# A three-layer transformer block: GpSimd's normalization unpaced, a group of constants issued later, the convolution moved by a step, the latent attention interleaved anew

## The chip, the cores and the metric

The kernel runs on one core of a Trainium2 chip, in one launch. The time is the device time in microseconds (us) of that core; the median of several runs counts. A core has five engines with instruction streams of their own: TensorE (PE: matmuls, PEld: its weight loads), VectorE (DVE), ScalarE (ACT), GpSimd (POOL) and SyncE (SP). They wait for each other by semaphores only. Operands lie in SBUF, matmul results in the eight banks of PSUM.

## The reference

256 tokens of width 1024 in float32. Three blocks follow one another: a first one, then layer 0 ("even") and layer 1 ("odd") of a second model. Cut to what matters:

```python
# first block
u, q, k, v = split(rms_norm(x) @ w_in)
y = concat(pool_mixer(u, w_pool), moba_attention(q, k, v, rel_bias)) @ w_out
x = x + rms_norm(y); x = x + rms_norm(conv_ffn(rms_norm(x)))          # d_ff 2816
x = x + (p @ w_ple) * sigmoid(x @ w_ple_gate)
# layer 0
b_g, c_g, h, q, k, v = split(x @ ev_w_in)
z = c_g * h                                   # causal, width 3, 512 channels
ya = b_g * (z * w[2] + shift(z, 1) * w[1] + shift(z, 2) * w[0])
y = concat(ya, swa_sink_attention(q, k, v)) @ ev_w_out
# layer 1
gq, gk, gv, g_low, gr, c_q, c_kv, k_r = split(x @ od_w_in)
yc = rms_norm_2(gla(gq, gk, gv, g_low)) * silu(gr)
q = rope(rms_norm_2(c_q) @ w_uq); k, v = split(rms_norm_2(c_kv) @ w_ukv)   # MLA, 4 heads
yd = softmax(causal(q @ k.T * scale)) @ v
y = concat(yc, yd) @ od_w_out
# behind the mixer of each of the two layers
x = layer_norm(ALPHA * x + y); x = layer_norm(ALPHA * x + swiglu(x))
```

## The kernel before

**Weights.** All weights stream from HBM as 284 units of 128 x 1024 floats (512 KB) through eight slots (`raw`), in the order in which TensorE uses them. float32 is computed as three matmuls of rounded halves: ScalarE writes `w_hi`, the unit rounded to fp32r (`split_hi`), and VectorE writes the remainder `w_lo = raw - w_hi` (`split_lo`). Both together are called a split here. Units of projections that need their rows' mean taken off are "centred" and cost ScalarE two passes (L889, L892) and VectorE a scalar_tensor_tensor (L1228) in place of L894 and L1231. SyncE fetches a unit into a slot when the unit that was there before is split.

**Order.** The order on each engine is that of the program text, written by hand. `step()` on ScalarE and VectorE makes one split ahead and moves on by a unit; `unit_done()` on ScalarE waits until TensorE has finished the unit counted last. Between steps both engines do their other work. So a `step()` ahead of an operation keeps that operation until the split's turn has come.

**Fillers.** On TensorE, `gla_filler(c, n)` and `mix_filler(c, n)` are the chunks (24 matmuls each, 8 output chunks x 3) of the out projection for operand chunk c; they fill the time in which attention is worked on by the other engines. They wait until `mix_ready` counts n pieces of the operand. With `half=0` or 1 a filler does half of the output chunks.

**GpSimd** normalizes x for the residual (`normed_x`) during feed forward 2 and 3 (those of layers 0 and 1): four products of `y` and `rinv` (L342, 128 x 512), eight scale-and-shifts (L346, 128 x 256), then three sums (`sum_x`). `chunk_passed(j)` waits for `h_ready`, which VectorE counts once for each hidden chunk, so that each of these 15 operations comes behind another hidden chunk. `rinv` is the inverse deviation of every token, copied by VectorE just ahead of the first hidden chunk. VectorE makes a hidden chunk with L1501, L1502, L1509, L1511, L1513 (rounding) and L1514 (remainder, 128 x 256); TensorE waits for it with the down projection.

**Constants.** `late_consts` are seven tensors that are not wanted at the start: wpool 256 KB, masks 384, p 256, rope 128, gmask 512, spans 576, w_gate 33, together 2.15 MB. ScalarE issues their DMAs on its own queue in the loop of 16 steps of the first projection. TensorE waits for all seven (`late_loaded`) ahead of L611, behind the second of four token units, and GpSimd ahead of its cast of gmask (L316).

**MLA stage.** In layer 1, TensorE ends the projections of the gate `gr` (two units, L1184 on ScalarE) and of keys and values (`ukv`, L822 to L824), and between them spreads the gated linear attention's norm (`spread`). VectorE gates the result (`gla_gate(0)` and `(1)`, L1775, L1371, L1372) as the operand of the fillers. Then come two pairs of heads, 8 and 9. Each goes from TensorE's scores through VectorE's `pair_shift` (L1391), ScalarE's `pair_exp` (L968), VectorE's `pair_scale` (L1414, L1417), TensorE's `pair_turn` (transposes, L559), ScalarE's `pair_copy` (L977) and TensorE's `mla_values` to VectorE's `mla_mix`.

Of the kernel before, what the change touches and what calls it, by code (L numbers as in the profile page):

```python
# [102 lines left out]
def build(nc, d, out):  # L103
    with ExitStack() as ctx:
# [170 lines left out]
        def _(pool):  # L275
# [41 lines left out]
            def chunk_passed(j):  # L317

                if j is not None:
                    pool.wait_ge(S["h_ready"], j)  # L320

            def sum_x(j=None):

                chunk_passed(j)
                chained(pool.tensor_tensor(x_sum[:], x[:, 0:4, :], x[:, 4:8, :], ALU.add))
                chunk_passed(j and j + 1)
                chained(pool.tensor_tensor(x_sum[:, 0:2, :], x_sum[:, 0:2, :], x_sum[:, 2:4, :], ALU.add))
                pool.tensor_tensor(x_sum[:, 0, :], x_sum[:, 0, :], x_sum[:, 1, :], ALU.add).then_inc(S["x_summed"], 1)
# [8 lines left out]
            def normed_x(gain, shift, layer, scaled, j):  # L337

                pool.wait_ge(S["rinv_copied"], scaled)
                for i in range(4):  # L340
                    chunk_passed(j + 2 + i)
                    own.done(pool.tensor_tensor(pair(sq, i), pair(y, i), over(rinv[:, 0:SEQ], 2), ALU.mult))  # L342
                own.settle()
                for c in range(NCH):
                    chunk_passed(j + 6 + c)
# [4 lines left out]
                sum_x(j + 14)  # L350
# [8 lines left out]
            normed_x("ln_mix_g", "ln_mix_b", 0, 2, NFF)  # L359
# [11 lines left out]
            normed_x("ln_mix_g", "ln_mix_b", 1, 4, 2 * NFF)  # L371
# [5 lines left out]
        def _(pe):  # L377
# [433 lines left out]
            out_chunk(chunk(6, 0), mix_hi, mix_lo)  # L811
            pe.wait_ge(S["gla_copied"], 1)
            spread([(2 * h + t, 2 + h // 2, h % 2 * SEQ + t * P) for h in range(GLA_H) for t in range(2)])

            s = take()
            for h in range(MLA_H):
                w = slice(h * P, h * P + P)
                three(chunk(4 + h // 2, h % 2), w_hi[:, s, w], w_lo[:, s, w], op_hi[:, 6, :], op_lo[:, 6, :], True, True)
            pe.wait_ge(S["gr_done"], 4)
# [5 lines left out]
            given(m)  # L825

# [49 lines left out]
        def _(act):  # L876
# [341 lines left out]
        def _(dve):  # L1218
# [407 lines left out]
            for c in range(18):  # L1626
                step()
                if c == 12:
# [3 lines left out]
                if c == 13:  # L1632
# [144 lines left out]

            dve.wait_ge(S["spread_done"], stats.n)
# [25 lines left out]
            step()  # L1804
# [33 lines left out]
def stream_of(i):  # L1838
# [23 lines left out]
    parts += [np.concatenate([q[:P], q[P:]], 1)[None], gr[2:], np.concatenate(kk + vv, 1)[None],  # L1862
# [87 lines left out]
```

## Time and profile before

| | before |
|---|---|
| median of 3 runs | 943.18 us (942.22 to 943.95) |
| the profiled run's own time | 943.18 us |
| its span | 940.4 us |
| TensorE busy | 900.7 us (96%) |
| VectorE busy | 688.5 us (73%) |
| ScalarE busy | 503.2 us (54%) |
| GpSimd busy | 126.7 us (13%) |
| granted TensorE clock, mean | 0.987 |

The profile is of one execution. Its times count from the start of the span. An engine's busy share counts its instructions only, not its waits. The clock is the share of full speed (2.4 GHz) that the chip granted to TensorE. In the chain of work that ended last TensorE has 86% of the span, VectorE 6% and ScalarE 4%.

### The profile page before, as it was taken

Reading aid. Unit: us, or ns where it says so; the run is one execution under the profiler, and the core shown is the slowest. Engines: PE = TensorE matmul, PEld = TensorE weight load, DVE = VectorE, ACT = ScalarE, POOL = GpSimd, SP = SyncE. Lnnn points to the kernel's source line nnn. Section 1 sums busy time; section 2 is a strip of 40 time slices with the busy share of each in tenths; the row PEclk is TensorE's granted clock in tenths of the full one; section 3 lists DMA queues with packets and bytes.
Section 4 is the critical chain, followed back from the end, with each engine's and each line's share of the span. In section 5 each row is a group of like instructions: output and inputs, shape, how many; then the busy total and the mean of one; then the engine's idle time right before and its main releaser. Section 6 shows DMA issues by size and latency. Waiting matters only on the chain.

```text
span 940.4 us, 19410 instructions
## 1 busy us (share of the span) xinstructions
PE 900.7 (96%) x7394; PEld 880.5 (94%) x7394; DVE 688.5 (73%) x1138; ACT 503.2 (54%) x743; POOL 126.7 (13%) x80
## 2 busy tenths in 40 slices
PE   6999799999998999999999999989999999999995
PEld 5989799999998999989999999989889899999995
DVE  5975796777777865878866686778767677667667
ACT  6354443343333554867555555556377554554453
POOL 1000100000000023001232220302030023224011
PEclk9999899999998999999999999999999999999998
DMA  8953265555564455434655555543334265565531
GB/s 302 334 202 98 70 195 181 198 172 179 187 194 143 157 177 182 147 127 145 205 177 187 187 186 166 176 144 104 99 104 135 91 208 177 176 197 181 180 111 45
DMA packets 44005, 155.73 MB, mean 166 GB/s; under 512 B 5066, under 2 KB 5557, under 8 KB 43957
## 3 DMA queue, kind: packets, MB, share of 16 engines
q1 hardware_dynamic: 42192, 151.12, 49.0%
q10 hardware_dynamic: 1317, 2.35, 0.7%
q0 software_dynamic: 448, 1.59, 0.6%
q8 instruction: 34, 0.56, 0.2%
q14 instruction: 14, 0.11, 0.0%
HBM read 153.97 MB, written 1.06 MB: 165 GB/s over the span
## 4 chain that ended last, share of the span: by engine, by line
PE 86%; DVE 6%; ACT 4%; issue 2%; DMA 1%; POOL 0%; SPq 0%; ACTq 0%; DVEq 0%
PE ps L391 25%; PE ps L393 25%; PE ps L392 25%; PE ps L415 1%; PE ps L408 1%; PE ps L409 1%; PE ps L468 1%; PE ps L487 1%; DVE w_lo L1231 1%; PE ps L450 1%; PE ps L452 1%; PE ps L451 1%; PE ps L731 1%; DMA raw<-in_stream 1%; PE ps L710 1%
## 5 line engine op out<-in xcount | busy, mean ns | idle before, releaser
L391 PE MATMUL ps<-op_hi,w_hi 128*128 128x258 f32 (+1 forms) x1372 | 389.9, 284 | 0.9 <-DVE op_lo L1372 0.9
L393 PE MATMUL ps<-op_hi,w_lo 128*128 128x258 f32 (+1 forms) x1372 | 387.9, 283 | 0.0
L392 PE MATMUL ps<-op_lo,w_hi 128*128 128x258 f32 (+1 forms) x1372 | 387.0, 282 | 0.0
L1231 DVE TENSOR_TENSOR w_lo<-raw,w_hi 128x1024 fp32r<-128x1024 f32 x224 | 282.9, 1282 | 28.7 <-ACT w_hi L894 27.0
L894 ACT ACTIVATE w_hi<-raw 128x1024 fp32r<-128x1024 f32 x224 | 231.3, 1050 | 64.8 <-PE ps L393 50.4
L391 PEld LDWEIGHTS ps<-op_hi,w_hi 128*128 128x128 f32 x1372 | 259.5, 189 | 2.6 <-issue 2.3
L392 PEld LDWEIGHTS ps<-op_lo,w_hi 128*128 128x128 f32 x1372 | 260.5, 190 | 0.1
L393 PEld LDWEIGHTS ps<-op_hi,w_lo 128*128 128x128 f32 x1372 | 259.6, 189 | 0.0
L391 PE MATMUL ps<-mix_hi,w_hi 128*128 128x256 f32 x720 | 206.4, 287 | 3.9 <-DVE w_lo L1228 2.3
L392 PE MATMUL ps<-mix_lo,w_hi 128*128 128x256 f32 x720 | 203.4, 282 | 0.0
L393 PE MATMUL ps<-mix_hi,w_lo 128*128 128x256 f32 x720 | 203.4, 282 | 0.0
L391 PEld LDWEIGHTS ps<-mix_hi,w_hi 128*128 128x128 f32 x720 | 136.4, 189 | 8.2 <-issue 7.8
L392 PEld LDWEIGHTS ps<-mix_lo,w_hi 128*128 128x128 f32 x720 | 136.5, 190 | 0.1
L393 PEld LDWEIGHTS ps<-mix_hi,w_lo 128*128 128x128 f32 x720 | 136.4, 189 | 0.0
L1228 DVE SCALAR_TENSOR_TENSOR w_lo<-raw,row_mean,w_hi 128x1024 fp32r<-128x1024 f32 x60 | 86.5, 1443 | 11.2 <-ACT w_hi L892 11.2
L1012 ACT ACTIVATE proj<-proj,shift_col 128x256 f32<-128x256 f32 x44 | 22.4, 510 | 110.9 <-DVE shift_col L1502 110.9
L889 ACT ACTIVATE w_hi<-raw 128x1024 fp32r<-128x1024 f32 x60 | 63.1, 1051 | 31.2 <-PE ps L393 31.2
L892 ACT ACTIVATE w_hi<-raw,row_mean 128x1024 fp32r<-128x1024 f32 x60 | 69.2, 1153 | 1.9
L286 POOL TENSOR_TENSOR tok_rinv<-tok_var,minus_half 128x2 f32<-128x2 f32 (+2 forms) x10 | 10.6, 1059 | 423.4 <-DVE tok_var L1280 423.4
L1010 ACT ACTIVATE proj<-proj 128x256 f32<-128x256 f32 x22 | 9.2, 418 | 89.4 <-DVE proj L1498 89.4
L346 POOL TENSOR_SCALAR x<-sq,vec 128x256 f32<-128x256 f32 x16 | 39.9, 2492 | 98.4 <-DVE mix_lo L1514 98.4
L1509 DVE TENSOR_TENSOR proj<-ps,rinv 128x256 f32<-128x256 f32 x44 | 18.6, 423 | 43.9 <-PE ps L393 43.9
(243 smaller groups left out, 906.2 us busy)
## 6 DMA issues: line engine op xcount, KB each, us to landing
raw<-in_stream SPq DMA_DIRECT2D x284, 512.0 KB, 3.6
x<-in_x SPq DMA_DIRECT2D x4, 256.0 KB, 5.4
bias<-bias_rows POOLq DMA_DIRECT2D x1, 1024.0 KB, 8.1
result<-x SPq DMA_DIRECT2D x4, 256.0 KB, 2.4
spans<-in_spans ACTq DMA_DIRECT2D x1, 576.0 KB
bias<-bias_rows POOLq DMA_DIRECT2D x1, 512.0 KB, 11.1
proj<-in_gmask ACTq DMA_DIRECT2D x1, 512.0 KB
masks<-in_masks ACTq DMA_DIRECT2D x1, 384.0 KB
```

The costliest lines, as they stand in the source:

```text
L286: m = pool.tensor_tensor(tok_rinv[:, 0:n], tok_var[:, 0:n], minus_half[:, 0:n], ALU.pow)
L346: pool.tensor_scalar(x[:, c, :], sq[:, c, :], vcol(gain, layer * 8 + c), vcol(shift, layer * 8 + c), ALU.mult, ALU.add).then_inc(S["x_norm ...
L391: pe.matmul(o, wh, xh, start=start, stop=False, **kw)
L392: pe.matmul(o, wh, xl, start=False, stop=False, **kw)
L393: return pe.matmul(o, wl, xh, start=False, stop=stop, **kw)
L889: own.done(act.activation(w_hi[:, s, :], raw[:, s, :], ACT.Copy, scale=-1.0 / D, accum_out=row_mean[:, s:s + 1]))
L892: m = act.activation(w_hi[:, s, :], raw[:, s, :], ACT.Identity, bias=row_mean[:, s:s + 1])
L894: m = act.activation(w_hi[:, s, :], raw[:, s, :], ACT.Copy)
L1012: m = act.activation(gate[:, c, :], gate_n[:, c, :], ACT.Silu, bias=shift_col[:, c:c + 1])
L1228: m = dve.scalar_tensor_tensor(w_lo[:, s, :], raw[:, s, :], row_mean[:, s:s + 1], fp(w_hi[:, s, :]), ALU.add, ALU.subtract)
L1231: m = dve.tensor_tensor(w_lo[:, s, :], raw[:, s, :], fp(w_hi[:, s, :]), ALU.subtract)
L1509: chained(dve.tensor_tensor(conv[:, c, :], chunk(5 + 2 * c, 0), rinv[:, 0:SEQ], ALU.mult))
```

## The change

It has four parts.

1. **GpSimd**: `chunk_passed` is gone. `normed_x` and `sum_x` run without waits on `h_ready`, from the copy of `rinv` on.
2. **Constants**: ScalarE issues the seven DMAs of `late_consts` behind twelve steps and a `unit_done()`; before, behind seven steps.
3. **Convolution** of layer 0 on VectorE: the product z, the taps, the gate's product and the operand (`put_mix`) come one step later each.
4. **MLA stage**: the unit of keys and values is taken ahead of the second unit of `gr`, in the stream, on TensorE and on ScalarE. `pair_exp(8)` stands ahead of two splits instead of behind them. The first filler is halved around the scores of pair 8; turns and values of both pairs stand at other places among the fillers. VectorE has a `step()` ahead of the gates and shifts pair 8 between the two gates, with two steps ahead of `pair_scale(8)`.

```diff
@@ GpSimd @@
-            def normed_x(gain, shift, layer, scaled, j):
+            def normed_x(gain, shift, layer, scaled):
                 pool.wait_ge(S["rinv_copied"], scaled)
                 for i in range(4):
-                    chunk_passed(j + 2 + i)
                     own.done(pool.tensor_tensor(pair(sq, i), pair(y, i), over(rinv[:, 0:SEQ], 2), ALU.mult))
                 own.settle()
                 for c in range(NCH):
-                    chunk_passed(j + 6 + c)
                     pool.tensor_scalar(x[:, c, :], sq[:, c, :], vcol(gain, layer * 8 + c),
@@ ScalarE, first projection @@
-            for c in range(16):
-                step()
-                if c == 6:
-                    for name, ap in late_consts:
-                        act.dma_start(ap, d[name]).then_inc(S["late_loaded"], 16)
+            for c in range(12):
+                step()
+            unit_done()
+            for name, ap in late_consts:
+                act.dma_start(ap, d[name]).then_inc(S["late_loaded"], 16)
+            for _ in range(4):
+                step()
@@ VectorE, layer 0: 12, 13, 14, 15 become 13, 14, 15, 16 @@
-                if c == 12:
+                if c == 13:
                     dve.wait_ge(S["evac"], EV_EVEN + 12)
@@ TensorE, MLA @@
-            pe.wait_ge(S["mla_evac"], 1)
-            pe.wait_ge(S["rope_done"], 1)
+            pe.wait_ge(S["mla_evac"], 3)
+            gla_filler(0, 18, 0)
+            pe.wait_ge(S["gr_done"], 4)
+            mla_scores(0)
             pe.wait_ge(S["gla_normed"], 2)
-            gla_filler(0, 18)
-            pe.wait_ge(S["mla_evac"], 3)
-            mla_scores(0)
+            gla_filler(0, 18, 1)
+            mla_scores(1)
             gla_filler(1, 18)
-            mla_scores(1)
+            pair_turn(8, 18)
             gla_filler(2, 20)
-            pair_turn(8, 20)
+            mla_values(0)
             gla_filler(3, 20, 0)
-            mla_values(0)
+            pair_turn(9, 20)
             gla_filler(3, 20, 1)
-            pair_turn(9, 20)
-            mix_filler(4, 22)
             pe.wait_ge(S["mix_ready"], 22)
             mla_values(1)
+            mix_filler(4, 22)
@@ VectorE, MLA @@
+            step()
             dve.wait_ge(S["spread_done"], stats.n)
...
             gla_gate(0)
-            gla_gate(1)
-            step()
-            step()
             causal = over(masks[:, 0, :], 2)
             pair_shift(8, causal, False)
-            step()
+            gla_gate(1)
+            step()
+            step()
+            pair_scale(8, False)
             pair_shift(9, causal, False)
-            pair_scale(8, False)
             step()
             pair_scale(9, False)
+            step()
```

ScalarE in the MLA stage. `proj<-ps` is the gate's silu, `bias<-ps` are the copies of keys and values, each pair of rows `w_hi` is a centred split, `work` are the exponentials of pair 8. Before:

```order
L1184 ACTIVATE proj<-ps 128x256
L889 ACTIVATE w_hi,row_mean<-raw 128x1024
L892 ACTIVATE w_hi<-raw,row_mean 128x1024
L1188 ACTIVATE bias<-ps 64x512 x2
L1191 ACTIVATE bias<-ps 128x512 x2
L889 ACTIVATE w_hi,row_mean<-raw 128x1024
L892 ACTIVATE w_hi<-raw,row_mean 128x1024
L889 ACTIVATE w_hi,row_mean<-raw 128x1024
L892 ACTIVATE w_hi<-raw,row_mean 128x1024
L968 ACT_TABLE_LOAD
L968 ACTIVATE work,pair_stat<-work,pair_stat 128x128 x2
```

And of the change (lines are lower by five to seven):

```order
L1182 ACTIVATE bias<-ps 64x512 x2
L1185 ACTIVATE bias<-ps 128x512 x2
L882 ACTIVATE w_hi,row_mean<-raw 128x1024
L885 ACTIVATE w_hi<-raw,row_mean 128x1024
L1189 ACTIVATE proj<-ps 128x256
L961 ACT_TABLE_LOAD
L961 ACTIVATE work,pair_stat<-work,pair_stat 128x128 x2
L961 ACTIVATE work,pair_stat<-work,pair_stat 128x256 x2
L882 ACTIVATE w_hi,row_mean<-raw 128x1024
L885 ACTIVATE w_hi<-raw,row_mean 128x1024
L882 ACTIVATE w_hi,row_mean<-raw 128x1024
```

The copies stand ahead of the split that was ahead of them, and the exponentials ahead of the two splits that were ahead of them.

VectorE at the same place, from the gates on, before (`proj<-proj,vec,ps` applies the norm; `proj<-proj` is the gate's product, `op_hi` and `op_lo` the operand):

```order
L1228 SCALAR_TENSOR_TENSOR w_lo<-raw,row_mean,w_hi 128x1024
L1781 SCALAR_TENSOR_TENSOR proj<-proj,vec,ps 128x512 x2
L1775 TENSOR_TENSOR proj<-proj 128x512
L1371 CAST op_hi<-proj 128x2x256
L1372 TENSOR_TENSOR op_lo<-proj,op_hi 128x2x256
L1775 TENSOR_TENSOR proj<-proj 128x512
L1371 CAST op_hi<-proj 128x2x256
L1372 TENSOR_TENSOR op_lo<-proj,op_hi 128x2x256
L1228 SCALAR_TENSOR_TENSOR w_lo<-raw,row_mean,w_hi 128x1024 x2
L1391 ISA work,pair_stat<-ps,masks 128x128
```

And of the change, the shift of pair 8 (L1388) to its scale (L1411, L1414):

```order
L1225 SCALAR_TENSOR_TENSOR w_lo<-raw,row_mean,w_hi 128x1024 x2
L1779 SCALAR_TENSOR_TENSOR proj<-proj,vec,ps 128x512 x2
L1772 TENSOR_TENSOR proj<-proj 128x512
L1368 CAST op_hi<-proj 128x2x256
L1369 TENSOR_TENSOR op_lo<-proj,op_hi 128x2x256
L1388 ISA work,pair_stat<-ps,masks 128x128
...
L1401 TENSOR_SCALAR pair_stat<-pair_stat 128x4
L1772 TENSOR_TENSOR proj<-proj 128x512
L1368 CAST op_hi<-proj 128x2x256
L1369 TENSOR_TENSOR op_lo<-proj,op_hi 128x2x256
L1225 SCALAR_TENSOR_TENSOR w_lo<-raw,row_mean,w_hi 128x1024 x2
L1411 RECIPROCAL pair_stat<-pair_stat 128x4
```

There are two remainders ahead of the norm where one was, and two between the shift of pair 8 and its scale.

## Rows read from the trace of the kernel before

**Rows 1.** The page, part 1: busy time and share of the span.
```profile
PE 900.7 (96%) x7394; PEld 880.5 (94%) x7394; DVE 688.5 (73%) x1138; ACT 503.2 (54%) x743; POOL 126.7 (13%) x80
```

**Rows 2.** Timeline, GpSimd: start, duration, instruction, count, idle before and releaser.
```profile
601.12 6.26 POOL L334 TENSOR_TENSOR x<-x,x_sum 128x512 f32<-128x512 f32 x4 [46.71 <-ACT x_sum L953]
...
786.07 2.65 POOL L346 TENSOR_SCALAR x<-sq,vec 128x256 f32<-128x256 f32 x1 [6.45 <-DVE mix_lo L1514]
```

**Rows 3.** Timeline, VectorE in feed forward 2, beside GpSimd, in feed forward 3.
```profile
435.63 0.29 DVE L1513 CAST mix_hi<-proj 128x256 fp32r<-128x256 f32 x1
435.96 0.43 DVE L1514 TENSOR_TENSOR mix_lo<-proj,mix_hi 128x256 fp32r<-128x256 f32 x1
...
601.21 1.35 DVE L1513 CAST mix_hi<-proj 128x256 fp32r<-128x256 f32 x1
602.60 1.40 DVE L1514 TENSOR_TENSOR mix_lo<-proj,mix_hi 128x256 fp32r<-128x256 f32 x1
603.91 2.32 DVE L1228 SCALAR_TENSOR_TENSOR w_lo<-raw,row_mean,w_hi 128x1024 fp32r<-128x1024 f32 x1
...
747.96 1.28 DVE L1228 SCALAR_TENSOR_TENSOR w_lo<-raw,row_mean,w_hi 128x1024 fp32r<-128x1024 f32 x1 [0.88 <-ACT w_hi L892]
...
786.02 1.23 DVE L1231 TENSOR_TENSOR w_lo<-raw,w_hi 128x1024 fp32r<-128x1024 f32 x1
```

**Rows 4.** Timeline, TensorE at the first hidden chunks of feed forward 2 and 3.
```profile
436.49 0.36 PE L391 MATMUL ps<-mix_hi,w_hi 128*128 128x256 f32 x1
...
749.40 0.36 PE L391 MATMUL ps<-mix_hi,w_hi 128*128 128x256 f32 x1 [2.34 <-DVE w_lo L1228]
```

**Rows 5.** Timeline of the first block: the last constant's issue, and what waits for them.
```profile
31.80 0.56 ACTq L1069 DMA_DIRECT2D w_gate<-in_w_gate  x1
...
48.72 1.06 ACT L894 ACTIVATE w_hi<-raw 128x1024 fp32r<-128x1024 f32 x1 [1.79 <-PE ps L393]
49.02 2.09 POOL L316 CAST gmask<-proj 128x1024 uint8<-128x1024 f32 x1 [22.94 <-DMA w_gate<-in_w_gate]
...
54.01 0.59 PE L611 MATMUL ps<-proj,wpool 128*128 128x256 f32 x2
```

**Rows 6.** Windows: stretch, length, busy PE PEld DVE ACT POOL, clock, DMA share, GB/s.
```profile
34.00:54.00 20.00, 20.00 (x147) 18.97 (x147) 16.75 (x27) 7.43 (x7) 2.09 (x1) 1.00 0.98 375
```

**Rows 7.** Timeline of layer 0 around the convolution: VectorE, ScalarE, TensorE.
```profile
374.64 1.22 DVE L1231 TENSOR_TENSOR w_lo<-raw,w_hi 128x1024 fp32r<-128x1024 f32 x1
...
377.40 1.15 ACT L892 ACTIVATE w_hi<-raw,row_mean 128x1024 fp32r<-128x1024 f32 x1
...
380.36 1.28 DVE L1228 SCALAR_TENSOR_TENSOR w_lo<-raw,row_mean,w_hi 128x1024 fp32r<-128x1024 f32 x1
...
384.81 1.23 DVE L1372 TENSOR_TENSOR mix_lo<-sq,mix_hi 128x1024 fp32r<-128x1024 f32 x1
...
388.11 0.39 PE L391 MATMUL ps<-mix_hi,w_hi 128*128 128x256 f32 x1
```

**Rows 8.** Timeline of the MLA stage: ScalarE, TensorE, VectorE, TensorE.
```profile
697.48 0.39 ACT L1184 ACTIVATE proj<-ps 128x256 f32<-128x256 f32 x1 [0.23 <-PE ps L393]
...
698.12 2.02 PE L487 MATMUL ps<-ident,tok_rinv 128*128 128x128 f32 x16 [0.68 <-POOL tok_rinv L286]
...
700.18 1.41 DVE L1781 SCALAR_TENSOR_TENSOR proj<-proj,vec,ps 128x512 f32<-128x512 f32 x2 [1.62 <-PE ps L487]
...
703.83 0.36 PE L391 MATMUL ps<-op_hi,w_hi 128*128 128x256 f32 x1 [0.88 <-DVE op_lo L1372]
```

**Rows 9.** Groups by line, MLA stage: count, busy us, mean ns, idle before.
```profile
L968 ACT ACTIVATE work<-work,pair_stat 128x128 f32<-128x128 f32 (+1 forms) x8 | 3.5, 442 | 0.0
L1391 DVE CUSTOM_DVE_ANT_0 work<-ps,masks 128x128 f32<-128x128 f32 (+1 forms) x8 | 2.4, 354 | 1.3 <-PE ps L550 1.3
L1417 DVE TENSOR_TENSOR work<-work,pair_stat 128x256 f32<-128x256 f32 (+1 forms) x4 | 2.1, 555 | 0.1
```

**Rows 10.** Windows: a stretch at the lower granted clock.
```profile
99.60:106.30 6.70, 4.09 (x19) 3.83 (x19) 5.55 (x11) 3.52 (x8) 0.00 (x0) 0.50 0.00 0
```

More of the change, by code:

```diff
@@ L316, in _, with sum_x @@
             pool.tensor_copy(gmask[:], gmask_f).then_inc(S["pool_const"], 1)
[L317 to L324, printed above, removed]
+            def sum_x():
                 chained(pool.tensor_tensor(x_sum[:], x[:, 0:4, :], x[:, 4:8, :], ALU.add))
-                chunk_passed(j and j + 1)
                 chained(pool.tensor_tensor(x_sum[:, 0:2, :], x_sum[:, 0:2, :], x_sum[:, 2:4, :], ALU.add))
@@ L349, in normed_x @@
                 pool.wait_ge(S["x_normed"], 8 * norms[0])
-                sum_x(j + 14)
+                sum_x()
             norms = [0]
@@ L358, in _ @@
             inverse_root(4)
-            normed_x("ln_mix_g", "ln_mix_b", 0, 2, NFF)
+            normed_x("ln_mix_g", "ln_mix_b", 0, 2)
             centre_x(2)
@@ L370, in _ @@
             inverse_root(8)
-            normed_x("ln_mix_g", "ln_mix_b", 1, 4, 2 * NFF)
+            normed_x("ln_mix_g", "ln_mix_b", 1, 4)
             centre_x(4)
@@ L810, in _ @@
             token_means(4, [(2 * h, 2, [sq[:, h, :]]) for h in range(GLA_H)])
-            out_chunk(chunk(6, 0), mix_hi, mix_lo)
-            pe.wait_ge(S["gla_copied"], 1)
-            spread([(2 * h + t, 2 + h // 2, h % 2 * SEQ + t * P) for h in range(GLA_H) for t in range(2)])
             s = take()
+            pe.wait_ge(S["mla_evac"], 1)
+            pe.wait_ge(S["rope_done"], 1)
             for h in range(MLA_H):
                 w = slice(h * P, h * P + P)
-                three(chunk(4 + h // 2, h % 2), w_hi[:, s, w], w_lo[:, s, w], op_hi[:, 6, :], op_lo[:, 6, :], True, True)
-            pe.wait_ge(S["gr_done"], 4)
+                three(chunk(h // 2, h % 2), w_hi[:, s, w], w_lo[:, s, w], op_hi[:, 6, :], op_lo[:, 6, :], True, True)
+            pe.wait_ge(S["gr_done"], 3)
             for t in range(2):
@@ L825, in _ @@
             given(m)
+            pe.wait_ge(S["gla_copied"], 1)
+            spread([(2 * h + t, 2 + h // 2, h % 2 * SEQ + t * P) for h in range(GLA_H) for t in range(2)])
+            out_chunk(chunk(5, 0), mix_hi, mix_lo)
             def mla_scores(p):
@@ L1180, in _ @@
             m.then_inc(S["gla_copied"], 1)
-            for i in range(2):
-                step()
-                unit_done()
-                act.activation(proj[:, 10 + i, :], chunk(7 - i, 0), ACT.Silu).then_inc(S["gr_done"], 1)
+            step()
+            unit_done()
+            act.activation(proj[:, 10, :], chunk(7, 0), ACT.Silu).then_inc(S["gr_done"], 1)
             step()
@@ L1193, in _ @@
             step()
+            unit_done()
+            act.activation(proj[:, 11, :], chunk(5, 0), ACT.Silu).then_inc(S["gr_done"], 1)
+            pair_exp(8, False)
             step()
-            pair_exp(8, False)
             step()
@@ L1643, in _ @@
                         own.settle()
-                if c == 14:
+                if c == 15:
                     chained(dve.tensor_tensor(sq[:, 0:4, :], sq[:, 0:4, :], proj[:, 0:4, :], ALU.mult))
-                if c == 15:
+                if c == 16:
                     put_mix(0, 4, sq[:, 0:4, :])
@@ L1784, in _ @@
             gla_gate(0)
+            causal = over(masks[:, 0, :], 2)
+            pair_shift(8, causal, False)
             gla_gate(1)
@@ L1861, in stream_of @@
     vv = [ukv[:, h * 192 + 64:h * 192 + 192] for h in range(MLA_H)]
-    parts += [np.concatenate([q[:P], q[P:]], 1)[None], gr[2:], np.concatenate(kk + vv, 1)[None],
+    parts += [np.concatenate([q[:P], q[P:]], 1)[None], gr[2:3], np.concatenate(kk + vv, 1)[None], gr[3:],
               units_of(i["od_w_out_2"][0], "in"),
```

6 lines of the change are left out of this document (2 added, 4 removed).

## The prediction

> **What bounds the kernel.** TensorE is busy 96% of the span, 7394 matmuls at 0.122 us each [rows 1]. The rest, some 40 us, is all there is to win, and a change matters only where TensorE stands still, or is made to. I read the timeline of TensorE for its gaps, then that of the engine which each gap waits for. The order of work on ScalarE (rounds a weight unit, "split"), VectorE (its remainder) and TensorE is fixed by hand, so a later piece moves everything behind it on its engine. All four parts move work; none takes any away. One part gives GpSimd more to do at once, which VectorE feels; the others put a split or a transfer ahead of something that TensorE needs.
>
> **GpSimd unpaced.** The waits on `h_ready` kept its four `pair` products and eight scale-and-shifts one hidden chunk apart. Without them they start when `rinv` is copied, which is when VectorE makes the first hidden chunk, on which TensorE stands. Four such two-input operations in a row take 6.26 us [rows 2]. Beside them VectorE's rounding L1513 took 1.35 us for 0.29, L1514 1.40 for 0.43, the centred remainder L1228 2.32 for 1.28 [rows 3]: about +1.05 each. PSUM-reading operations keep their time. In feed forward 2 the hidden chunk passes L1513 and L1514 before TensorE's 436.49 [rows 4]: 1.06 + 0.97 = **+2.0**. In feed forward 3 TensorE waits 2.34 us for a remainder and goes on at 749.40 [rows 4]; L1513, L1514 and L1228 grow by 3.1, of which VectorE's 0.88 of idle ahead of L1228 [rows 3] takes one part: **+2.2**. The scale-and-shift has one tensor from SBUF. Beside the one of 2.65 us [rows 2] VectorE's remainder kept 1.23 us [rows 3], so I take nothing for these. Sum **+4.2**; from 0 (TensorE covered by something I missed) to +3.2 twice (all three operations held, no slack).
> That the two share is also in the Trainium skill, "SBUF — State Buffer", section "SBUF: two separate sides": the pair of ports that VectorE and GpSimd share is locked for a whole instruction, and the other is fully blocked. The two-input rows agree. By that rule without exception the scale-and-shifts would hold VectorE too; what that would cost is the second rival.
>
> **Constants later.** Seven transfers, 2.15 MB, are issued on ScalarE's queue; TensorE needs them ahead of 54.01 (the pooling matmuls) [rows 5]. Now they are issued behind the twelfth finished unit, in place of the split at 48.72 [rows 5]. Seven issues at about 0.5 us (the last took 0.56 [rows 5]) are 3.6 us, so the last stands at 52.3. How fast they then arrive isn't shown alone. In 34 to 54 us the DMA engines moved 375 GB/s at a share of 0.98 [rows 6]; 2.15 MB at that rate are 5.9 us. While ScalarE issues it splits nothing, no raw slot comes free, and the weight stream falls quiet, so I give the constants the whole rate from about 50.7, the middle of the issues: **56.6**, +2.6 against 54.01. The lower bound is the last issue plus 2.3 us, 54.6, **+0.6**. The upper one is how long they took before, when the stream ran beside them: from the issue at 31.80 to GpSimd's cast at 49.02 [rows 5], 17.2 us; behind 52.3 this gives 69.5, **+15.5**. I take +2.6, near the lower end, as the stream has nothing to fetch.
>
> **Convolution one step later.** TensorE wants `mix_hi` at 388.11 and had it from 384.81 + 1.23 = 386.04 [rows 7], 2.1 us ahead. Before, the taps sat behind a remainder that was ready early; now behind one that waits for ScalarE's 377.40 + 1.15 = 378.55 [rows 7]. Remainder and taps are 5.7 us (from 374.64 to 380.36 before), and from there to the operand's end 380.36 to 386.04 is another 5.7. The operand comes at 378.55 + 11.4 = 390.0: **+1.9**. From 0 (ScalarE earlier) to +3.
>
> **MLA stage.** Four moves here, costed as the stalls that they give TensorE behind its row at 703.83 [rows 8]; its own work there stays the same.
> First filler. At 697.48, when a unit's silu (0.39 for half the columns) began [rows 8], now stand the four copies of keys and values, about 0.48 each, 1.9; then comes the centred split: two passes, the second 1.15 us (as at 377.40 [rows 7]), the first about as long, 2.3, so until 701.7. VectorE has one more `step` ahead of the gates and must wait for it: its remainder, 1.28 (as at 380.36 [rows 7]), ends at 702.9, where the gate's chain began at 700.18 [rows 8]. From there to the filler it is 3.65 as before (703.83 - 700.18): 706.6, **+2.8**.
> First turn. The filler's first half (12 matmuls, 1.4), the scores 1.1: 709.1. VectorE's shift of pair 8 is 4 x 0.35 and a negation, 1.5 with its start (L1391 [rows 9]), then ScalarE's exponentials, 4 x 0.44 = 1.8 (L968 [rows 9]): 712.8. Behind them stand **two** centred splits, 4.6, until 717.4; on VectorE two `step`s stand ahead of `pair_scale(8)`, which waits for the second: remainder 1.2, scale 1.3 (two of 0.555 [rows 9] and a reciprocal), 719.8. TensorE has the other half filler, scores and one filler to do, 1.4 + 1.1 + 2.9, and is at `pair_turn(8)` at 715.0: a stall of **4.9**. Before, the splits were ahead of the exponentials and only one stood between them and the turn.
> Second turn. Shift 9 (1.5), exponentials (1.8), the copy of turn 8 (0.8), a split (2.3), its remainder (1.2) and scale 9 (1.3) are 8.9 behind 719.8: 728.7. TensorE has the filler 2, values and half a filler and gets there 2.2 early: **+2.2**. `mla_values(1)` now waits for a remainder and `put_mix`, another 0.5 to **0.7**. The sum is 2.8 + 4.9 + 2.2 + 0.7 = **+10.6**, so the out projection ends that much later. Cover: everything here lies on TensorE's path, as fillers are all it has. Bounds: +2.8 (only the first term, if splits are overtaken by nothing TensorE asks for) to +13 (each of eight hand-overs 0.3 dearer).
>
> **Clock.** After idle time before 99.6 TensorE ran at the granted clock 0.50 (1.2 GHz) for 6.7 us, in which it was 4.09 busy [rows 10]; half of 3.4 to 4 us is about 2 us lost. A stall of 5 us in the MLA stage is the likely place: **+2**, from 0 to +4 (twice).
>
> **Sum.** Profiled run 943.18, span 940.4, 2.8 around it, and that run is the median of the runs shown. 943.18 + 4.2 + 2.6 + 1.9 + 10.6 + 2 = **964.5**.
>
> **Rivals.**
> Faster: interleaving takes out two waits of TensorE, 0.68 at 698.12 (for the inverse root) and 0.88 at 703.83 [rows 8], with the restart of the matmuls behind each about 1.9. That holds if ScalarE's third split is done before the spread, by 700.0, so that `step` costs nothing; then the keys' copies are early, no stall follows, and parts one to three are hidden: 943.2 - 1.9 = **941.3**, faster by 0.2%. Against it: ScalarE's copies come at the unit's end and no sooner than 697.5, and 4.2 us of work follow. Chance 0.03. The same with its gain used up, 943: 0.03.
> Scale-and-shifts hold VectorE. Eight of 2.65 us are 21 us, over two hidden chunks of 72 matmuls (8.8 us). VectorE has three remainders, L1513 and L1514 per chunk, five operations x 1.05 = 5.3 on a load of 6.4 (73% [rows 1]): 11.7 for 8.8, +2.9 a chunk, +5.8 a stage, of which half runs into chunks made ahead: +6 for two stages, **970**. Against it: VectorE's row at 786.02 [rows 3]. Chance 0.07. This is how the lock of the Trainium skill's "SBUF — State Buffer" would show here, if it were taken for every pair of operations.
> Constants as slow as before: +15.5 in place of +2.6, **977**. Chance 0.07.
> Only the MLA stage's first term counts, as ScalarE's splits are wanted no sooner: 964.5 - 7.8 - 1 = **956**. Against it: VectorE's order puts both `step`s ahead of the scale, whatever TensorE wants. Chance 0.10.
> My forecast has the rest, 0.70.
>
> **How the numbers follow.** Unknown costs move the forecast by -6 (the lower bounds of the constants, taps and clock) to +6. The range reaches down past the weak MLA case with its own lower bounds, **951**, and up over the port case, **973**; the slow constants, the faster case and no change, 0.13, lie outside, with a little of the forecast's tails. A measurement of this kernel tells 0.2% from no change: faster 0.03, same 0.03, slower 0.94.
>
> **What would show it.** GpSimd's products in one row behind `rinv` and VectorE's L1510 and L1511 at 1.3 to 1.4 us beside them; GpSimd's cast of `gmask` at 56 to 57, TensorE waiting there; the operand of the convolution ending near 390; TensorE waiting about 4, 5 and 2 us in the MLA stage, the longest ahead of `pair_turn(8)`; clock 0.5 behind it. The prediction is wrong if VectorE keeps its short times beside GpSimd, if ScalarE issues early, or if the filler starts by 704.

## The result and the profile after

| | before | changed |
|---|---|---|
| median | 943.57 us (942.22 to 946.49, 4 runs) | 969.83 us (969.38 to 970.06, 4 runs) |
| ratio | 1 | 1.0261, 95% interval 1.0243 to 1.028 |
| span of the profiled run | 940.4 us | 967.2 us |
| mean granted TensorE clock | 0.987 | 0.979 |

The changed kernel is 26.3 us slower by the medians and 24.6 by the ratio; its 21 executions on record took from 965.8 to 970.4 us. I had forecast 21.3 (964.5, range 951 to 973). TensorE does the same 7394 matmuls, but is busy for a smaller share of a longer span. GpSimd's busy time even falls, from 126.7 [rows 1] to 94.2 us. The page, part 1, of the changed kernel:

```profile
PE 909.2 (94%) x7394; PEld 887.3 (92%) x7394; DVE 685.3 (71%) x1138; ACT 503.0 (52%) x743; POOL 94.2 (10%) x80
```

To see where the time went I took the same matmul in both timelines and subtracted its start times, from the first matmul to the last. This **lag** changes only at a few places (changes of 0.3 us and less are left out):

| place | lag goes from, to | growth | forecast |
|---|---|---|---|
| first stage, 12 to 18 us | 0.2 to 1.8 | 1.6 | none |
| wait for the constants | 1.8 to 6.1 | 4.3 | 2.6 |
| behind it, clock 0.50 | 6.1 to 8.9 | 2.8 | in the 2 of the clock |
| around 305, where the lower clock is the shorter one in the changed kernel | 9.0 to 8.2 | -0.8 | none |
| first filler of layer 0 (convolution) | 8.2 to 10.3 | 2.1 | 1.9 |
| feed forward 2, first hidden chunk | 10.1 to 12.0 | 1.9 | 2.0 |
| around 626, where only the kernel before is at the lower clock | 12.0 to 10.5 | -1.5 | none |
| MLA stage | 10.5 to 22.3 | 11.8 | 10.6 |
| feed forward 3, first hidden chunk | 22.3 to 24.3 | 1.9 | 2.2 |
| behind it, clock 0.50 | 24.3 to 26.7 | 2.5 | in the 2 of the clock |

The timeline rows that end the waits, TensorE of the changed kernel in the order of the table (start, duration, instruction, then in brackets the idle time ahead and what ended it). They answer to [rows 4, 5, 7, 8]:

```profile
60.10 1.22 PE L602 MATMUL ps<-proj,wpool 128*128 128x256 f32 x2 [4.16 <-DMA w_gate<-in_w_gate]
...
398.42 0.36 PE L382 MATMUL ps<-mix_hi,w_hi 128*128 128x256 f32 x1 [2.03 <-issue]
...
448.51 0.36 PE L382 MATMUL ps<-mix_hi,w_hi 128*128 128x256 f32 x1 [2.06 <-issue]
...
716.90 0.36 PE L382 MATMUL ps<-op_hi,w_hi 128*128 128x256 f32 x1 [3.40 <-issue]
...
731.86 0.90 PE L550 MATMUL ps<-ident,work 128*128 128x128 f32 x3 [4.64 <-DVE work L1414]
...
740.53 0.66 PE L550 MATMUL ps<-ident,work 128*128 128x128 f32 x4 [0.84 <-DVE work L1414]
...
773.65 0.55 PE L382 MATMUL ps<-mix_hi,w_hi 128*128 128x256 f32 x1 [4.27 <-DVE w_lo L1225]
```

"issue" at three of them means that the profile shows no releaser; the row of VectorE that ends right before says it: the convolution's operand (L1369) at 397.09 + 1.23 = 398.32, the hidden chunk's remainder (L1511) at 447.04 + 1.37 = 448.41, the gate's operand (L1369) at 716.11 + 0.69 = 716.80.

The windows of the changed kernel in which the clock was low (stretch, length, busy PE PEld DVE ACT POOL, clock, DMA share, GB/s), in order of time. The second is the one of [rows 10], longer here, and the third has its like in the kernel before at 301 to 308 (0.52), shorter here. The last 7 to 8 us, at 0.50 in both kernels, are left out:

```profile
59.00:66.00 7.00, 5.90 (x14) 4.71 (x15) 2.01 (x5) 0.00 (x0) 1.03 (x1) 0.51 0.56 219
106.00:117.00 11.00, 6.56 (x31) 6.21 (x32) 9.46 (x21) 4.53 (x10) 0.71 (x1) 0.53 0.03 12
311.00:315.00 4.00, 3.29 (x15) 3.29 (x16) 2.31 (x4) 0.51 (x1) 0.58 (x2) 0.57 0.01 2
717.00:722.00 5.00, 5.00 (x26) 4.70 (x27) 0.48 (x5) 0.00 (x0) 0.00 (x0) 0.66 0.00 0
731.00:735.00 4.00, 3.14 (x16) 3.14 (x17) 2.08 (x11) 1.78 (x9) 0.00 (x0) 0.57 0.45 159
772.00:780.00 8.00, 6.35 (x33) 6.38 (x33) 7.53 (x10) 4.59 (x6) 7.90 (x7) 0.57 0.46 148
```

Four of the six stretches are new: each stands behind one of the long waits. Over the span, 967.2 x 0.021 = 20.3 us of clock are lost against 940.4 x 0.013 = 12.2. That is not all lost time, as TensorE stands for a part of these stretches anyway.

GpSimd and VectorE beside each other at feed forward 3 (timeline of the changed kernel), which answer to [rows 2, 3]:

```profile
767.02 5.41 POOL L334 TENSOR_TENSOR sq<-y,rinv 128x512 f32<-128x512 f32 x4 [2.98 <-DVE rinv L1454]
772.53 8.62 POOL L337 TENSOR_SCALAR x<-sq,vec 128x256 f32<-128x256 f32 x8
...
768.63 1.26 DVE L1510 CAST mix_hi<-proj 128x256 fp32r<-128x256 f32 x1
769.93 1.37 DVE L1511 TENSOR_TENSOR mix_lo<-proj,mix_hi 128x256 fp32r<-128x256 f32 x1
771.23 2.28 DVE L1225 SCALAR_TENSOR_TENSOR w_lo<-raw,row_mean,w_hi 128x1024 fp32r<-128x1024 f32 x1
773.43 0.41 DVE L1498 TENSOR_TENSOR proj<-ps,rinv 128x256 f32<-128x256 f32 x1
773.76 0.14 DVE L1499 COPY shift_col<-ps 128x1 f32<-128x1 f32 x1
773.83 1.21 DVE L1228 TENSOR_TENSOR w_lo<-raw,w_hi 128x1024 fp32r<-128x1024 f32 x1
...
775.93 0.46 DVE L1510 CAST mix_hi<-proj 128x256 fp32r<-128x256 f32 x1
776.42 0.66 DVE L1511 TENSOR_TENSOR mix_lo<-proj,mix_hi 128x256 fp32r<-128x256 f32 x1
```

Beside the four products the rounding, its remainder and the weight's remainder (1.26, 1.37 and 2.28 us) take 0.94 to 1.0 us longer than the short ones in [rows 3]. Beside the scale-and-shifts the weight's remainder keeps its 1.21, but the next hidden chunk's rounding takes 0.46 us for 0.29 and its remainder 0.66 for 0.43: a small delay, not a hold for the whole operation.

### The profile page after: what moved, and what is told of

Read it like the earlier page. It is cut to its first block, busy times and chain, and to the rows that moved or that the text cites. A ratio compares the mean times of both kernels' runs of the same rounds, so it can differ in the third digit from the quotient of the medians.

```text
span 967.2 us, 19403 instructions
## 1 busy us (share of the span) xinstructions
PE 909.2 (94%) x7394; PEld 887.3 (92%) x7394; DVE 685.3 (71%) x1138; ACT 503.0 (52%) x743; POOL 94.2 (10%) x80
## 3 DMA queue, kind: packets, MB, share of 16 engines
HBM read 153.97 MB, written 1.06 MB: 160 GB/s over the span
## 4 chain that ended last, share of the span: by engine, by line
PE 83%; DVE 8%; ACT 5%; issue 2%; DMA 1%; POOL 0%; ACTq 0%; SPq 0%; DVEq 0%
PE ps L382 24%; PE ps L384 24%; PE ps L383 24%; PE ps L406 1%; PE ps L399 1%; DVE w_lo L1225 1%; PE ps L400 1%; ACT work L961 1%; PE ps L459 1%; PE ps L478 1%; DVE w_lo L1228 1%; DVE work L1388 1%; ACT w_hi L882 1%; PE ps L722 1%; ACT w_hi L885 1%
## 5 line engine op out<-in xcount | busy, mean ns | idle before, releaser
L1228 DVE TENSOR_TENSOR w_lo<-raw,w_hi 128x1024 fp32r<-128x1024 f32 x224 | 277.9, 1260 | 35.7 <-ACT w_hi L887 34.5
L1225 DVE SCALAR_TENSOR_TENSOR w_lo<-raw,row_mean,w_hi 128x1024 fp32r<-128x1024 f32 x60 | 80.2, 1337 | 22.5 <-ACT w_hi L885 22.4
L327 POOL TENSOR_TENSOR x<-x,x_sum 128x512 f32<-128x512 f32 x16 | 25.7, 1638 | 335.5 <-ACT x_sum L946 335.5
L286 POOL TENSOR_TENSOR tok_rinv<-tok_var,minus_half 128x2 f32<-128x2 f32 (+2 forms) x10 | 10.6, 1059 | 437.8 <-DVE tok_var L1277 437.8
```

The costliest lines, as they stand in the source:

```text
L286: m = pool.tensor_tensor(tok_rinv[:, 0:n], tok_var[:, 0:n], minus_half[:, 0:n], ALU.pow)
L327: pool.tensor_tensor(pair(x, i), pair(x, i), over(x_mean_sb, 2), ALU.subtract).then_inc(S["x_centred"], 1)
L1225: m = dve.scalar_tensor_tensor(w_lo[:, s, :], raw[:, s, :], row_mean[:, s:s + 1], fp(w_hi[:, s, :]), ALU.add, ALU.subtract)
L1228: m = dve.tensor_tensor(w_lo[:, s, :], raw[:, s, :], fp(w_hi[:, s, :]), ALU.subtract)
```

## The experiments

### Each part alone

The four parts of the diff, each applied alone to the kernel before.

```diff
@@ e_pool @@
-                    chunk_passed(j + 2 + i)
@@ e_consts @@
-                if c == 6:
+            for c in range(12):
+                step()
+            unit_done()
@@ e_conv @@
-                if c == 12:
+                if c == 13:
@@ e_mla @@
+            step()
             dve.wait_ge(S["spread_done"], stats.n)
```

Of each part a line or two are shown; its edit is the whole part.

> Only GpSimd's part of the change: normed_x and sum_x without waits on h_ready. My theory (four two-input products stand beside VectorE's first hidden chunk in feed forward 2 and 3 and cost each of its operations about 1.05 us): TensorE goes on 2.0 us later in feed forward 2 and 2.2 later in 3, and in stage 3, where TensorE already waited 2.3 us, a longer wait may bring the lower granted clock for another 2; 945.3 to 949.6. Rival (the scale-and-shifts hold VectorE too): 6 us or more on top, 955. Rival (these stages have slack): 943.2.

> Only the constants' issue behind twelve steps and unit_done. The changed kernel lost 4.4 us ahead of the pooling matmuls and 2.8 behind them at the lower clock. Theory (both belong to this part, whatever else is changed): 943.4 + 7.2 = 950.6, with a wait of 4.3 us at L611 and a clock of 0.5 behind it. Rival (the changed kernel's late start of 1.7 us is also this part's): 952.3. Rival (the price was only this high with the other parts): 946.

> Only the convolution of layer 0 one step later. Theory (mix operand late by 1.9 us, nothing given back): 945.3 to 945.6, a TensorE gap of 2 us ahead of mix_filler(0) at about 388 to 390. Rival (hidden, since attention behind it waits for VectorE anyway): 943.4.

> Only the MLA stage's part. The changed kernel's TensorE lag grew by 11.8 us from the start of the stage to its end. Theory (the whole lag is this part's own, with 4.9 us at the first turn behind two centred splits): 943.4 + 11.8 = 955.2. Rival (part of the lag came from what the other parts had already made late, as splits were behind): 950 or less.

| | median | ratio, 95% interval |
|---|---|---|
| before, same chips | 942.41 us | 1 |
| e_pool | 947.59 | 1.0058 (1.0032 to 1.0083) |
| e_consts | 947.32 | 1.0082 (1.005 to 1.0113) |
| e_conv | 944.68 | 1.002 (1.0004 to 1.0037) |
| e_mla | 956.66 | 1.0154 (1.0123 to 1.0185) |

All four cost time. By the medians they add up to 5.2 + 4.9 + 2.3 + 14.3 = 26.6 us, near the 26.3 of the whole. The ratios' excesses, 0.58 + 0.82 + 0.20 + 1.54 = 3.1%, lie somewhat above its 2.6%, within their intervals. In **e_pool** the lag grows by 1.9 us at each of the two first hidden chunks (the second from 1.1 to 3.1), and a stretch of lower clock comes behind each. The second of these can't be put down to GpSimd for sure: e_conv and e_consts9 have one at the same place (0.81 in 748 to 757), behind the 2.3 us wait that the kernel before has too. In **e_conv** the filler starts at 390.11 for the 388.11 of [rows 7], as forecast, and the median moves by 2.3 us (1.9 by the ratio). In **e_mla** the lag goes from 0.1 to 12.8 over the stage, so the stage's price is its own; the interval (+11.6 to +17.4) takes in my 955.2.

**e_consts** tells the constants' two terms apart. Its median lies nearer to the last rival's 946 than to my 950.6 (by its ratio it would be 950), but at the place the two terms are as I had them: the lag grows by 4.1 us at the wait and by 2.8 behind it. It falls again to 4.5 further on, where the stretches of lower clock around 305 and 626 are shorter than in the kernel before, or missing. Its timeline, ScalarE's first and last issue and TensorE:

```profile
48.62 0.33 ACTq L1069 DMA_DIRECT2D wpool<-in_wpool  x1
...
51.59 0.41 ACTq L1069 DMA_DIRECT2D w_gate<-in_w_gate  x1
52.10 3.90 ACT L894 ACTIVATE w_hi<-raw 128x1024 fp32r<-128x1024 f32 x4 [8.06 <-PE ps L452]
...
58.05 0.79 PE L611 MATMUL ps<-proj,wpool 128*128 128x256 f32 x1 [3.91 <-DMA w_gate<-in_w_gate]
```

The issues begin where I had put them (48.7) and are through at 52.0; the last byte landed at 57.6 by the DMA records of ScalarE's queue, whose first one started at 50.05. So 1.4 us pass from the first issue until anything moves, and then 2.2 MB take 7.5 us, some 290 GB/s. I had let them start later, at 50.7, but gave them 375 GB/s, and put the whole set at 56.6. The rest of the wait is the other side: in the changed kernel TensorE's late start moved the issues with it (first one at 50.42), so that the wait was as long there though everything was 1.8 us later.

### GpSimd: the place or the pace

Against e_pool; the call's argument and `chunk_passed` are cut here:

```diff
+            def normed_x(gain, shift, layer, scaled, j):
                 pool.wait_ge(S["rinv_copied"], scaled)
+                pool.wait_ge(S["h_ready"], j + 2)
```

> GpSimd's part alone, but normed_x waits once, until VectorE has counted the second hidden chunk; from there its four products, eight scale-and-shifts and the sums run without waits. Theory (the price is that four two-input products stand beside the first hidden chunks, where TensorE waits for VectorE; a little later the operand and the splits are ahead): within 1 us of the kernel before, 942 to 943.5. Rival (operations back to back cost the same wherever they stand, or the scale-and-shifts hold VectorE): 946 to 948, as in the run with this part alone.

Measured: 943.44 us, ratio 1.0006 (0.9985 to 1.0028). One wait in place of fourteen is enough (the third sum never had one of its own): the loss is the place. GpSimd's row shows that the products still stand beside VectorE's work (8.06 us for the four, a rounding beside them 1.27 us for 0.29), but there VectorE is ahead of TensorE, whose lag doesn't grow at all in feed forward 2. In 3 it grows by 1.0 us, but behind a remainder at 770, which stands beside the sums, and not at the first hidden chunk. GpSimd's row in feed forward 2:

```profile
439.89 8.06 POOL L335 TENSOR_TENSOR sq<-y,rinv 128x512 f32<-128x512 f32 x4 [9.32 <-DVE mix_lo L1506]
448.05 10.17 POOL L338 TENSOR_SCALAR x<-sq,vec 128x256 f32<-128x256 f32 x8
```

### The constants three units earlier

```diff
-            for c in range(12):
+            for c in range(9):
                 step()
             unit_done()
```

> The constants' part with nine steps ahead of unit_done instead of twelve. In the run with this part alone the first issue stood at 48.62, the pooling matmuls at 58.05, 9.4 us on. Theory (what counts is issue to landing, 9 to 10 us, against TensorE's 54.0): the issues begin three units earlier, near 40.0, TensorE has them by 54, no wait and no lower clock behind it: 942 to 943. Rival (unit_done itself costs, as it keeps ScalarE from its splits for 8 us until the issues are through): a TensorE gap for w_lo of 1 to 4 us in 40 to 60, 944 to 947.

Measured: 942.58 us, ratio 1.0 (0.9979 to 1.0021). TensorE has no wait at the pooling matmuls, and none for `w_lo` in 40 to 60 us. `unit_done()` as such costs nothing; what counted was the issue against TensorE's need.

### MLA: which piece

```diff
# e_mla_scale
             gla_gate(1)
+            pair_scale(8, False)
             step()
             step()
-            pair_scale(8, False)
             pair_shift(9, causal, False)
# e_mla_step
-            step()
             dve.wait_ge(S["spread_done"], stats.n)
...
             gla_gate(1)
             step()
             step()
+            step()
             pair_scale(8, False)
```

> The MLA stage's part alone, with pair_scale(8) ahead of VectorE's two steps. Theory (a chain on ScalarE: the two centred splits also stand ahead of the exponentials of pair 9): the wait of 4.9 us at the first turn goes, but most of it comes back at mla_values(0), for the copy behind exponentials 9 (about 4 us), so TensorE gains 1.2 us in all: 955.4. Rival (the two remainders on VectorE ahead of the scale are the whole price): 956.7 - 4.9 - 1 for the clock = 950.8.

> The MLA stage's part alone, with VectorE's new step behind the gates (ahead of pair_scale(8)) instead of ahead of them. Theory (it costs 2.6 us at the first filler, and the chain of the pairs starts with the filler): the filler is back at 704 and everything behind is earlier by the same, 956.7 - 2.6 = 954.1. Rival (ScalarE's splits set the turns alone, so the gain at the filler is lost at the first turn): 956.7.

Measured: e_mla_scale 954.44 us (ratio 1.011, 1.0083 to 1.0137), e_mla_step 949.7 (1.0066, 1.0037 to 1.0095). Where e_mla waits for the first turn (first row), e_mla_scale has no wait there (second), and waits 4.0 us at the next place instead (third); e_mla_step's first filler is early (fourth) and its first turn waits as long as ever (fifth). The timelines of TensorE:

```profile
722.32 0.90 PE L559 MATMUL ps<-ident,work 128*128 128x128 f32 x3 [4.64 <-DVE work L1421]
```
```profile
719.94 0.82 PE L559 MATMUL ps<-ident,work 128*128 128x128 f32 x6
...
727.59 0.91 PE L839 MATMUL ps<-work,bias 128*128 128x256 f32 x2 [4.00 <-ACT work L979]
```
```profile
702.84 0.36 PE L391 MATMUL ps<-op_hi,w_hi 128*128 128x256 f32 x1 [0.69 <-issue]
...
716.18 0.44 PE L559 MATMUL ps<-ident,work 128*128 128x128 f32 x2 [4.64 <-DVE work L1421]
```

So the chain is on ScalarE: the two splits stand between the exponentials of pair 8 and those of pair 9, and TensorE meets them at one place or the next. Moving VectorE's scale gave 2.2 us by the medians, 4.1 by the ratios and 1.2 by the lag (12.7 to 11.5 over the stage), which is the 1.2 of my theory; the rival's 5.9 is not reached by any of the three. The step was dearer than I had expected: 7.0 us by the medians, 8.3 by the ratios and 5.2 by the lag over the stage (12.7 to 7.5), for 2.6. The wait at the first filler is 2.7 of it (3.43 to 0.69). The other half fits the clock: behind the filler's wait e_mla has the window below, in which 5.5 us of work at half the clock are 2.8 us lost, and the profile of e_mla_step has 1.00 in the same window. Both theories for this run had left that out.

```profile
705.00:712.00 7.00, 5.52 (x22) 5.19 (x23) 1.26 (x4) 0.00 (x0) 0.00 (x0) 0.51 0.13 51
```

### Extra matmuls in the waits

To part a wait from the clock behind it, extra matmuls (their result is overwritten) keep TensorE busy while it has nothing to do. The edit of e_consts_warm; e_after_warm has such loops in five waits:

```diff
+                    pe.wait_ge(S["evac"], EV_IN + 10)
+                    for _ in range(36):
+                        pe.matmul(chunk(0, 0), op_hi[:, 0, 0:P], op_hi[:, 1, 0:SEQ], start=True, stop=True)
                     pe.wait_ge(S["late_loaded"], 16 * len(late_consts))
```

> The constants' part alone, with 36 extra matmuls (128 x 256, 0.107 us each, 3.9 us; their result is overwritten) ahead of the wait for the constants. The wait of 3.9 us there was followed by some 5 us at the granted clock 0.50, which cost 2.4 us. Theory (the price has two terms, the wait, and the clock that falls while TensorE stands): the pooling matmuls stay at 58.0, the clock behind them is 1.00, the lag behind is 4 instead of 6.5 us: 945.0. Rival (the lower clock is not TensorE's idling, or the extra matmuls only delay): 947.3 or more.

> The whole change, with such extra matmuls in its five long waits: 36 ahead of the constants, 18 and 36 ahead of the first hidden chunk of feed forward 2 and 3, 28 ahead of the first filler, 40 ahead of the first turn. Theory (behind these waits the changed kernel lost 2.8, 1.8, some 0.8 and 2.1 us to the lower clock, where I had forecast 2 in all): 969.8 - 7 = 963, with the waits where they were, now filled. Rival (the lag behind each wait belongs to late splits): 969.

Measured: e_consts_warm 947.2 us (ratio 1.0039, 1.002 to 1.0058) against 947.32 of e_consts (1.0082, 1.005 to 1.0113). By the ratios 4 us came back, by the medians nothing, so the whole time falls on the rival's value and can't decide. The profiles show what happened at the place: the windows 56 to 64 of e_consts (first) and e_consts_warm (second).

```profile
56.00:64.00 8.00, 5.96 (x15) 4.75 (x16) 2.75 (x6) 0.00 (x0) 1.03 (x1) 0.57 0.62 239
```
```profile
56.00:64.00 8.00, 6.89 (x42) 5.66 (x42) 3.54 (x8) 0.00 (x0) 1.03 (x1) 1.00 0.66 245
```

The clock stays at 1.00 (2.4 GHz), and the lag no longer grows behind the wait, where it grew by 2.8 us. TensorE went on 0.9 us later than in e_consts (58.92 for 58.05), so 1.8 us are left of the gain: the lag ahead of feed forward 1 is 5.0 us where it was 6.8. Further on these are lost again, as the stretches of lower clock around 306 and 631 are the longer ones here.

e_after_warm is the plainer case: 964.17 us (ratio 1.0221, 1.0186 to 1.0257) against 969.83, so **5.7 us** came back by the medians, 3.8 by the ratios, from five groups of matmuls that compute nothing. Its four executions (963.0 to 965.3) all lie below the 21 of the changed kernel (965.8 to 970.4). Of the four new stretches of low clock its profile shows none; these are its windows behind the four waits:

```profile
57.00:64.00 7.00, 6.22 (x36) 4.88 (x34) 3.19 (x8) 0.14 (x1) 1.03 (x1) 1.00 0.56 207
716.00:723.00 7.00, 6.91 (x52) 6.41 (x51) 3.47 (x13) 2.02 (x9) 0.00 (x0) 1.00 0.03 7
729.00:735.00 6.00, 5.72 (x45) 5.31 (x44) 2.04 (x11) 3.78 (x12) 0.00 (x0) 1.00 0.32 99
770.00:778.00 8.00, 7.95 (x67) 7.77 (x66) 7.90 (x11) 4.60 (x6) 7.90 (x7) 1.00 0.46 149
```

Over these places TensorE's lag grows by 1.8 (constants), 1.6 (MLA stage) and 2.4 us (feed forward 3) less than in the changed kernel, 5.8 in all. The two profiled executions differ by only 3.9 us: the first stage was 2.4 us shorter here, but stretches of lower clock at other places, around 306, 635 and 659, took back 3.8. I had expected 7.

### A version that mends the order

```diff
# TensorE
             pe.wait_ge(S["mla_evac"], 3)
+            pe.wait_ge(S["gr_done"], 4)
+            mla_scores(0)
             gla_filler(0, 18, 0)
-            pe.wait_ge(S["gr_done"], 4)
-            mla_scores(0)
# ScalarE
             pair_exp(8, False)
             step()
-            step()
             pair_exp(9, False)
             pair_copy(8)
# VectorE: no step ahead of the gates
             gla_gate(1)
-            step()
-            step()
             pair_scale(8, False)
             pair_shift(9, causal, False)
+            step()
             step()
             pair_scale(9, False)
```

(The steps taken out stand behind `pair_copy(9)` and `mla_mix(1)`.)

> The MLA stage's part alone, with its orders mended: no step ahead of the gates; scores of pair 8 ahead of the first filler; pair_scale(8) and pair_shift(9) ahead of VectorE's steps; on ScalarE one split between exponentials 8 and 9 and the copy of turn 8 right behind. Theory (the loss is the order of the chain's pieces against the splits, not the interleaving as such): all three big waits go, the fillers end 0.5 us earlier than in the kernel before: 942.5. Rival (the split put off must be made up for, and TensorE waits for w_lo at the last fillers or in feed forward 3): 945 to 950.

> The mended MLA stage of the run before, with extra matmuls in the waits that the kernel before has too: 14 and 24 around 97 to 103, 10 ahead of feed forward 1's first hidden chunk, 20 at 300, 8 at 624, 18 ahead of the first hidden chunk of feed forward 3. Theory (each of these waits is followed by 3 to 7 us at the clock 0.50): about 3 us come back at 300 to 307, 1.7 at 625, none at 99 to 106, since TensorE waits for ScalarE's operand at 108.6 anyway, 1 in feed forward 3; with 0.9 of the MLA stage 936 to 938. Rival (the clock falls there in spite of the extra matmuls, or the waits grow by them): 941 to 943.

Measured: e_mla_tuned 941.64 us (ratio 0.999, 0.9973 to 1.0007), e_tuned_warm **939.79 us** (0.9965, 0.9949 to 0.9981, against 943.11). The mended stage has none of the three big waits and wins 0.5 us by the lag, as expected (it ends 0.9 us ahead of the kernel before, 0.4 of which stood ahead of the stage); its time can't be told from it. So the interleaving is not what costs, its order against the splits is. e_tuned_warm is faster than both kernels, than the one before by 3.3 us, less than the 5 to 7 forecast. The windows 99 to 107 and 300 to 308 of e_tuned_warm:

```profile
99.00:107.00 8.00, 7.02 (x55) 6.41 (x54) 7.01 (x15) 3.98 (x9) 0.72 (x1) 1.00 0.01 2
300.00:308.00 8.00, 8.00 (x56) 8.00 (x57) 5.70 (x14) 1.08 (x2) 0.90 (x2) 0.79 0.01 5
```

The first stretch keeps its full clock and gains nothing, as expected, since TensorE waits for ScalarE's operand there. At 300 the clock still falls, if for less (0.62 in 299 to 308 of e_mla_tuned, 0.81 here): the wait of 0.8 us ahead of the extra matmuls was left empty, they run at 0.21 us each from about 302 on, and the spread behind them starts at 303.6, 0.9 us later than in e_mla_tuned (302.67).

## Why the prediction was right, and where not

**What bounds the kernel**: right. Every microsecond lost is one in which TensorE stands or runs at the lower clock.

**GpSimd unpaced**, +4.2: 3.8 by the lag (1.9 and 1.9), with L1510 and L1511 at 1.26 to 1.37 us where I had 1.35 and 1.40. The scale-and-shifts cost VectorE 0.17 and 0.23 us on two operations where I had nothing, and TensorE nothing that its lag shows; e_pool_late shows that the place of the products was the whole price. That operations which read PSUM keep their time held for the 0.41 us ones, but not always: at 445.72 in e_pool_late one that reads `proj` and PSUM took 1.06 us for 0.49 beside the products. The rival of the scale-and-shifts holding VectorE is out. By the rule of the Trainium skill, "SBUF — State Buffer", section "SBUF: two separate sides", a VectorE operation with two inputs from SBUF is held by a GpSimd operation that reads SBUF, for the whole of it. The remainder at 773.83 is of this kind and took 1.21 us, so the measurement decides: the rule held beside the products and the sums, not beside the scale-and-shifts.

**Constants later**, +2.6: mis-sized. The wait was 4.16 us, the lag 4.3 (4.1 in e_consts). The issue time was right; the term that failed is the 5.9 us at 375 GB/s from 50.7, where e_consts shows 7.5 us from 50.05, some 290 GB/s, and then 0.5 us until TensorE goes on. GpSimd's cast of `gmask` began at 60.1 where I had 56 to 57. The middle value between my bounds was too near to the lower one.

**Convolution**, +1.9: 2.1 in the changed kernel and alone. In e_conv the split ahead of the taps waited for ScalarE until 378.56, where I had 378.55, and the operand came at 390.01, where I had 390.0.

**MLA stage**, +10.6: 11.8 by the lag, but with another make-up. The waits were 3.4, 4.6, 0.8 and 0.3 us where I had 3.7, 4.9, 2.2 and 0.7; against the 0.88 that the first was before, they add 8.3. The second turn's wait was smaller than forecast; that fits TensorE itself getting there late, at 0.57 of its clock in 731 to 735. The other 3.5 us of the stage fit the clock: 0.66 in 717 to 722 and 0.57 in 731 to 735 are 1.7 us each. So that 10.6 came near 11.8 is in part luck: the waits were 2.3 us less, and clock that I had under another heading made up for it. Two sums for the first turn had slipped: 709.1 + 1.5 + 1.8 is 712.4 and not 712.8, and 709.1 + 1.4 + 1.1 + 2.9 is 714.5 and not 715.0; the two slips cancel in the stall. The place and the mechanism (two centred splits ahead of the scale) held; that a stall taken out at one hand-over comes back at the next is shown by e_mla_scale.

**Clock**, +2: the step that failed. I counted one stretch behind one stall. There were four new ones, and one of before was missing: 8.1 us more of lost clock over the span by the means, and e_after_warm gives 3.8 to 5.7 us back by putting matmuls into the waits. "A stall of 5 us in the MLA stage is the likely place" was too narrow; waits of 3.4, 4.2, 4.3 and 4.6 us all had one behind them. By the lag the stretches behind these waits cost 2.8 + 3.5 + 2.5 = 8.8 us, and shorter or missing ones elsewhere gave 2.3 back: 6.5 where I had 2, and 4 as the upper bound.

**The sum.** The lag at the last matmul is 26.4 us against 21.3. The clock is 4.5 over its forecast, the constants 1.7, the first stage 1.6, for which I had nothing, and the convolution 0.2; the waits of the MLA stage are 2.3 under theirs and GpSimd's term 0.4. So the total is nearer than its terms are. Against the ratio's 24.6 us it is 3.3 short.

What stays open is the first stage. TensorE starts a matmul of 256 columns each 0.21 us until 18.0 there and until 14.2 in the kernel before. That is its spacing at the granted clock 0.50, as behind 112 in the changed kernel. The windows view gives 1.00 for these first us, but the trace has no record of the granted clock before 14.22 and 18.00, where the faster spacing begins, so this 1.00 is no reading. The likely account is the lower clock until then, at 1.2 GHz. The profiles of e_mla_step and e_mla_scale have a late start too (17.1 and 18.0), and nothing of their code differs at that place from before; e_after_warm has the change's own code there and 12.1. So it belongs to the execution and not to the change; no run shows what sets it.

## What to carry to other kernels

When a change puts a wait on the engine that bounds a kernel, count the wait and then a second term for the clock behind it: here 26 us were some 18 us of waits, and 4 to 6 us came back when only the clock was kept up. Taking a piece out from behind a split on one engine is worth little (1.2 us of 4.6 here) while the same split stands ahead of the next piece on another; follow the chain through both orders until it meets slack. Work for a side engine is best placed by what runs beside it: the same GpSimd operations cost nothing that the time shows once they start behind the second hidden chunk.

## What the runs showed of the hardware

- Whether the clock falls behind a given wait is not the same from run to run. The kernel before has 0.89 in 620 to 635 (wait of 1.05 us ahead of 624.75), e_conv and e_pool, the same code and the same wait there, have 1.00. Behind the wait of 2.06 us at 448.51 the changed kernel has 1.00 in 448 to 456; behind 2.05 us at the same place e_pool has 0.79 in 437 to 445. The kernel before took from 939.3 to 946.6 us over all its executions, so the time of one says little about a few us.
- GpSimd's scale-and-shifts took 2.65 us each when they stood alone [rows 2] and about 1 us in a row of eight: 8.62 and 9.99 us for the eight in the changed kernel, 7.68 and 10.17 in e_pool_late.
- Beside GpSimd's products and sums VectorE is held for about as long as the operation lasts: beside a product of 1.3 us a cast lost 1.0 us, beside a sum of 2.55 us it took 2.36 us for 0.29 (timeline of e_pool, below). Beside scale-and-shifts of 1.1 us each it lost 0.17.

```profile
448.63 2.55 POOL L319 TENSOR_TENSOR x_sum<-x 128x1024 f32<-128x1024 f32 x1
...
448.97 2.36 DVE L1504 CAST mix_hi<-proj 128x256 fp32r<-128x256 f32 x1
```
